# Placing feed-forward steps by readiness, a tile-by-tile first block, and squares that follow residual chunk pairs

## The diff under test

It has four parts. `merge`: while a main step is free, a side step that has PE work is also taken if the model lets it start more than `slack` (0.15 us) before the main step could. The first block of every phase goes tile by tile (all pairs of chunks of one tile, then the next tile), and the blocks of phases 2 to 7 are 6, 8 and 8 chunks in place of 8, 8 and 6. The squares of a norm become four steps of two chunks each, and a square behind a feed-forward waits for the residual chunks that it reads (`("xm", l, t, c + 1)`) and not for the whole tile (`("x", l, t)`). In the mixers the squares of the feed-forward norm stand among the last residual steps (`weave`; `ns[0]`, `ns[1]`).

```diff
--- before.py
+++ after.py
@@ -456,13 +456,21 @@
         free = qm and all(n in have for n in qm[0].need)
         pick = None
         if heads:
-            if not free:
-                pick = heads[0] if len(heads) == 1 else min(heads, key=lambda s: (max(dry(s, False), now), s.seq))
-            elif max(P.at["dve"], P.at["act"]) <= now + behind:
+            if free and max(P.at["dve"], P.at["act"]) <= now + behind:
                 for s in heads:
                     if dry(s, False) <= now + slack:
                         pick = s
                         break
+            if pick is None:
+                cand = []
+                for s in heads:
+                    t = max(dry(s, False), now)
+                    if not free or P.work > 0.0:
+                        cand.append((t, s.seq, s))
+                if cand:
+                    t, _, s = min(cand)
+                    if not free or t + slack < dry(qm[0], False):
+                        pick = s
         if pick is None:
             assert free, (qm and qm[0].need, [q[0].need for q in lanes.values() if q])
             pick = qm.popleft()
@@ -632,7 +640,7 @@
         gring = Ring(P, [s[:, :] for s in gslots])
 
         def blocks_of(p):
-            sizes = {1: (6, 8, 8), 8: (6, 6, 6, 4)}.get(p, (8, 8, 6))
+            sizes = (6, 6, 6, 4) if p == 8 else (6, 8, 8)
             return [(sum(sizes[:i]), g) for i, g in enumerate(sizes)]
 
         def plan_ffn(p, l):
@@ -716,13 +724,7 @@
                 for c in cs:
                     mm(got["b"][:, 0:n], onesb[:, :], hT[:, c, t0:t0 + n], start=(c == 0), stop=(c == NCH - 1))
 
-            def s1():
-                sq(0)
-                sq(2)
-
             def s2():
-                sq(4)
-                sq(6)
                 got["b"] = banks.get()
                 ones(range(0, 4))
 
@@ -733,7 +735,15 @@
                 act(rs[:, 0:n], rs[:, 0:n], AF.Exp, scale=-0.5)
                 banks.put(got["b"])
                 got["rs"] = rs
-            return [Step(s1, need, urgent=True, lane=lane), Step(s2, lane=lane), Step(s3, lane=lane)]
+            return [Step(lambda c=c: sq(c), [("xm",) + k[1:] + (c + 1,) for k in need], lane=lane) for c in (0, 2, 4, 6)] + [
+                Step(s2, lane=lane), Step(s3, lane=lane)]
+
+        def weave(body, tail):
+            at = len(body) - 4
+            out = body[:at + 2]
+            for i in range(2):
+                out += [tail[i], body[at + 2 + i]]
+            return out + tail[2:]
 
         def norm_steps(t, gbase, need=(), give=(), lane=0):
             t0, n = STS[t]
@@ -822,7 +832,7 @@
                 abs_ = {(pr, t): [x for jj in range(2) for x in ab(bi, c0, pr, jj, t, t == tiles[-1] and jj == 1)]
                         for pr in range(g // 2) for t in tiles}
                 ys = {(m, t): yy(bi, g, m, t, t == tiles[-1] and (m % 2 == 1),
-                                 [("x", l, t)] if final and m == NCH - 1 else ())
+                                 ([("xm", l, t, m)] + [("x", l, t)] * (m == NCH - 1)) if final else ())
                       for m in range(NCH) for t in tiles}
                 if p == 8 and final:
                     for t in tiles:
@@ -839,7 +849,10 @@
                         steps += abs_[pr, SAMPLE]
                     steps += [ys[m, SAMPLE] for m in range(NCH)]
                     continue
-                order = [(pr, t) for pr in range(g // 2) for t in tiles]
+                if bi == 0:
+                    order = [(pr, t) for t in tiles for pr in range(g // 2)]
+                else:
+                    order = [(pr, t) for pr in range(g // 2) for t in tiles]
                 for o_ in order:
                     steps += abs_[o_]
                 if final:
@@ -1035,8 +1048,11 @@
             steps = []
             for t in HALVES[half]:
                 need = [("x", l - 1, t)] if l > 0 else []
-                steps += pool_sample_steps(l, need) if t == SAMPLE else pool_prompt_steps(l, t, need)
-                steps += norm_steps(t, V_FFN + l * 8, give=[("fn", l, t)])
+                ns = norm_steps(t, V_FFN + l * 8, give=[("fn", l, t)])
+                if t == SAMPLE:
+                    steps += pool_sample_steps(l, need) + ns
+                else:
+                    steps += weave(pool_prompt_steps(l, t, need), ns)
             if half == 1:
                 steps.append(pool_out(l // 2))
             return steps
@@ -1366,15 +1382,19 @@
                 st(A.get("r1"), lane=PR)
                 st(es[6], lane=SS)
                 st(Bu.get("w1"), lane=BA)
+                ns = [None] * 3
+                if Bu and Bu["h"] == 3:
+                    ns = norm_steps(Bu["t"], V_FFN + l * 8, give=[("fn", l, Bu["t"])], lane=BA)
+                    steps.append(ns[0])
                 st(es[7], lane=SS)
                 st(A.get("tr"), lane=PR)
                 st(Bu.get("w2"), lane=BA)
+                steps.extend(ns[1:2] if ns[1] else [])
                 st(A.get("a"), lane=PR)
                 st(N.get("g2"), urgent=True, lane=PR)
                 st(Bu.get("w3"), lane=BA)
                 st(A.get("d"), lane=PR)
-                if Bu and Bu["h"] == 3:
-                    steps.extend(norm_steps(Bu["t"], V_FFN + l * 8, give=[("fn", l, Bu["t"])], lane=BA))
+                steps.extend(ns[2:] if ns[2] else [])
             return steps
 
         FA = Area(0)
@@ -1429,10 +1449,10 @@
             l, half = p // 2, p % 2
             if p == 0:
                 ps = pool_steps(0, 0)
-                each = 3 + NCH + 4 + 5
+                each = 6 + NCH + 4 + 8
                 p0, p1, p2 = ps[:each], ps[each:2 * each], ps[2 * each:]
-                side[p] += input_steps(0) + p0[:3] + input_steps(1) + p1[:3]
-                side[p] += p0[3:4] + [Step(pump_all, urgent=True)] + p0[4:] + p1[3:]
+                side[p] += input_steps(0) + p0[:6] + input_steps(1) + p1[:6]
+                side[p] += p0[6:7] + [Step(pump_all, urgent=True)] + p0[7:] + p1[6:]
                 side[p] += input_steps(SAMPLE) + p2[:1] + p2[1:]
                 continue
             if p == 1:
```

## The computation

```python
def rmsnorm(x, g):
    y = x * lax.rsqrt(jnp.mean(x * x, axis=-1, keepdims=True) + EPS)
    return y * g

def swiglu(h, w1, w3, w2):
    return (jax.nn.silu(h @ w1) * (h @ w3)) @ w2

for i in range(DEPTH):                       # 4
    h = rmsnorm(x, norm_mix[i])
    if i % 2 == 0:
        y, c = pool_mixer(h, ...)            # windows 2, 4, 8, 16, then a 256x256 matmul per group
    else:
        y, S = gla_mixer(h, ...)             # q|k|v|r projections, chunked recurrence, w_o
    x = x + y
    x = x + swiglu(rmsnorm(x, norm_ffn[i]), ffn_w1[i], ffn_w3[i], ffn_w2[i])
return rmsnorm(x, norm_final), ...
```

## Baseline

| | |
|---|---|
| time before, median of 3 runs | 2894.46 us (2888.89 to 2896.44) |
| the profiled execution's own time | 2892.66 us |
| span of its slowest core (core 1) | 2891.1 us |
| PE busy | 2779.9 us, 96% of the span |
| DVE, ACT, POOL busy | 1620.3, 1071.2, 440.6 us |
| chain that ended last | PE 90%, DVE 4%, ACT 2%, DMA 2% |
| PE waiting for DVE writing hT (line 584; all but a little at the start) | 35.3 us |
| PE waiting for DVE writing hT (line 594; the norms' products) | 22.4 us, 19 times |
| PE waiting for ACT writing hT (line 577; the norms' squares) | 17.6 us, 28 times |
| granted TensorE clock, mean | 0.974 |

### Profiler output for the unedited kernel

How to read it: one execution, slowest core, us unless ns; L and a number is a source line. 1 busy time by engine, 2 the same in 40 slices (tenths; PEclk the granted TensorE clock), 3 DMA queues, 4 the chain that set the end, 5 groups by cost and what they waited for, 6 DMA issues and landing times.

```text
span 2891.1 us, 40307 instructions; the slowest of 8 cores (2874.9 to 2891.1 us)
## 1 busy us (share of the span) xinstructions
PE 2779.9 (96%) x16192; PEld 1433.8 (50%) x16192; DVE 1620.3 (56%) x2770; ACT 1071.2 (37%) x1747; POOL 440.6 (15%) x623
## 2 busy tenths in 40 slices
PE   3789999999989999999999999999998999999998
PEld 2355545555535555544444555545544555556445
DVE  2753675566565666477447324656567565743333
ACT  2322435343465444133123214434356444414003
POOL 3111221121111111132112110111111110001110
PEclk7799999999989999999999999999999999999999
DMA  8049364778564556455654554568765464445661
GB/s 144 21 80 125 52 80 56 134 108 118 103 106 68 68 69 94 59 73 73 81 66 59 79 70 55 73 114 128 109 110 100 61 82 53 54 58 111 90 83 67
DMA packets 408598, 241.05 MB, mean 83 GB/s; under 512 B 44958, under 2 KB 398654, under 8 KB 408380
## 3 DMA queue, kind: packets, MB, share of 16 engines
q0 software_dynamic: 365936, 181.70, 50.6%
q1 hardware_dynamic: 42044, 56.50, 6.1%
q10 hardware_dynamic: 432, 0.29, 0.0%
HBM read 392.20 MB, written 28.83 MB: 146 GB/s over the span
## 4 chain that ended last, share of the span: by engine, by line
PE 90%; DVE 4%; ACT 2%; DMA 2%; issue 1%; POOL 0%; SPq 0%; ACTq 0%; DVEq 0%
PE ps L562 90%; DVE hT L594 1%; DMA arena<-xin 1%; DVE arena L599 1%; ACT hT L577 1%; DMA ngs<-arena 1%; ACT arena L577 1%; DVE xT L594 1%; DVE arena L594 1%; ACT L577 0%; DVE gb L584 0%; ACT rstd L577 0%; SPq L614 0%; DVE arena L584 0%; POOL fslot L614 0%
## 5 line engine op out<-in xcount | busy, mean ns | idle before, releaser
L562 PE MATMUL ps<-hT,fslot 128*128 128x512 bf16 (+1 forms) x7040 | 1359.6, 350 | 23.2 <-DVE hT L594 20.2
L562 PEld LDWEIGHTS ps<-hT,fslot 128*128 128x128 bf16 x7040 | 633.6, 99 | 687.7 <-DVE hT L594 44.2
L562 PE MATMUL ps<-gb,fslot 128*128 128x512 bf16 (+1 forms) x3376 | 649.0, 349 | 3.0 <-DVE gb L584 2.7
L577 ACT ACTIVATE fth<-ps 128x512 f32<-128x512 f32 (+1 forms) x440 | 231.7, 531 | 883.1 <-PE ps L562 807.1
L584 DVE TENSOR_TENSOR gb<-fth,ps 128x512 bf16<-128x512 f32 (+1 forms) x440 | 266.1, 607 | 494.6 <-PE ps L562 468.3
L614 POOL DMA_DIRECT2D fslot<-ffn_w x270 | 234.8, 871 | 1640.1 <-PE ps L562 1609.3
L562 PEld LDWEIGHTS ps<-gb,fslot 128*128 128x128 bf16 x3376 | 302.5, 98 | 320.3 <-issue 5.8
L584 DVE TENSOR_TENSOR xT<-ps,xT 128x512 f32<-128x512 f32 (+1 forms) x576 | 325.4, 607 | 134.0 <-PE ps L562 133.7
L577 ACT ACTIVATE arena<-arena 128x256 f32<-128x256 f32 (+4 forms) x432 | 215.7, 533 | 350.3 <-DVE arena L599 116.4
L562 PE MATMUL ps<-hT,gslot 128*128 128x512 bf16 (+1 forms) x1440 | 289.2, 351 | 38.9 <-DVE hT L584 35.3
L577 ACT ACTIVATE arena<-ps 128x512 f32<-128x512 f32 (+5 forms) x410 | 211.0, 538 | 302.1 <-PE ps L562 274.3
(11 more groups left out here) (59 smaller groups left out, 1409.0 us busy)
## 6 DMA issues: line engine op xcount, KB each, us to landing
fslot<-ffn_w POOLq DMA_DIRECT2D x234, 512.0 KB, 7.1
gslot<-gla_w_in POOLq DMA_DIRECT2D x32, 512.0 KB, 7.1
arena<-sg_in SPq DMA_DIRECT2D x64, 256.0 KB
ngs<-arena SPq DMA_DIRECT2D x64, 256.0 KB
fslot<-ffn_w POOLq DMA_DIRECT2D x36, 384.0 KB, 6.1
arena<-xin SPq DMA_DIRECT2D x17, 512.0 KB
y<-arena SPq DMA_DIRECT2D x17, 512.0 KB
gslot<-gla_w_in POOLq DMA_DIRECT2D x32, 256.0 KB, 6.4
```

Of the source, the lines that this page charges most:

```text
L562: return P.add("pe", lambda e: e.matmul(out, lhsT, rhs, start=start, stop=stop), reads=[lhsT, rhs], writes=[out], took=max(k, 128) / 2400. ...
L577: return P.add("act", lambda e: e.activation(out, in_, func, bias=bias, scale=scale), reads=reads, writes=[out], took=took)
```

## Measured

Change in run time: -0.69%.

The changed kernel takes 2871.7 us (median of 20 runs) against 2895.36 us for the kernel before (20 runs on the same chips): a ratio of 0.9931, 95% interval 0.9914 to 0.9948, so about 20 us or 0.7% less by the ratio, which is one of means, and 23 us by medians. Ratios, and the medians from here on, leave out the runs in which one die was held at a clearly lower clock; without them the two medians are 2871.3 and 2894.0 us. The profiled execution spans 2865.3 us on its slowest core, 2891.1 us before.

A forecast was written before the change was run, and what follows sets the result against it. TensorE was taken to bound the kernel nearly everywhere, with its idle and low-clock time to win. From 2894.5 us, 38 us won (36 at two phase starts, 2 elsewhere) and 4 us ring cost gave 2860 us, range 2842 to 2886.

The forecast's parts named there:

- The readiness rule: Outside the starts of phases 3 and 7: the new scheduler rule was counted as winning 2 us.
- Where the loss sat: Starts of phases 3 and 7: PE's idle time and time at low clock, together 49.5 us.
- that the tile order alone fills the gaps: Phase 3 start: tile 0's 96 matmuls, 21 us, lie over tile 1's chain, and tile 1's the same over the sample's.
- Squares that shorten the chain: Same phase starts: squares that start earlier shorten the tiles' chains; no size of their own given.
- The size of the gain: Starts of phases 3 and 7: 20 of 26.5 us idle and 16 of 23 us clock won, 36 us.
- The weight ring: Phases 3, 5, 7: first block holds all six slots until its last tile; 2.5 us a phase, 4 us in all.
- way to a slower kernel: Phases 2 to 7: ring stays dry, two landings or 12 us each, 73 us in all, about 2930 us; slower 0.09.

## Afterwards

### Why the time fell, and why by less than was forecast

The forecast was 2860 us (2842 to 2886); measured were 2871.7 us. Direction and range held; the gain was overstated (35 us forecast, 20 to 24 measured), and the reason given for it was half of the true one.

**The main cause.** PE (TensorE) idled and ran at a low clock at the starts of phases 3 and 7, where a half layer's feed-forward waits for a GLA layer and its norm, tile after tile. Idle time (length less PE busy) and clock loss (one less the granted clock, times the length) there, in two stretches of 150 and 130 us, add up to 50.1 us before and 20.7 us after, as means over the six cores of each profile that hold all matmul records: 29.4 us less, 10.7 of idle and 18.7 of clock. Two parts of the change did this together. The tile-by-tile first block alone gave 2897.0 us, no gain (medians over the runs that the ratios count; on that count the two kernels give 2894.0 and 2871.3 us); the whole change with the pair-by-pair order put back gave 2897.3 us, no gain; the whole change with the squares put back gave 2873.4 us, all of it. The tile order provides matmuls that don't depend on the next tile. The readiness rule changes what PE, which works through the order fixed at build time, meets first: GLA steps whose inputs are there go ahead of a main step whose norm isn't, and some of phase 2's output matmuls are left to lie over the first norm.

**Where the loss sat: right.** The forecast took both phase starts from the profile, 49.5 us of idle time and clock on core 1. The times of all kernels tried follow that sum, taken as a mean, in the main: 50.5 and 46.3 us where nothing was gained (2897 us), 41.4 us at 2889.6, 28.4 at 2883.7, 26.5 at 2877.2, 21.0 at 2873.4, 20.7 at 2871.3 us. Where the two part, some of it is idle time elsewhere: outside the two stretches, up to 2700 us, PE idles 71.7 us before, but 77.6 us with the pair order put back.

**The step that failed: that the tile order alone fills the gaps.** It was said that 21 us of tile 0's matmuls lie over the chain of tile 1, and tile 1's over the sample's; what lies over tile 0's own chain was not asked, and the readiness rule was given 2 us, elsewhere. With the tile order alone the waits for the norms around phase 3 on core 1 did fall at tile 1 (7.6 to 3.2 us) and the sample (3.6 to 2.3), but rose at tile 0 (3.5 to 8.8); around phase 7 they fell at the sample (2.5 us to none) and rose at tile 1 (0.8 to 4.1). For the old scheduler a main step was free as soon as its norm had been placed, not when it was done, so PE stood 4.98, 2.16 and 2.34 us before the first matmuls of the three tiles of phase 3. Putting the old rule back into the whole change cost 14 to 18 us (ratios to the kernel before of 0.9979 and 0.9931, medians of 2889.6 and 2871.3 us). The rule counts before and inside the block: in force only in the first blocks of phases 3 and 7 it gave 2883.7 us, only outside them 2877.2 us. Even outside them it acts on the two phase starts: against the old rule throughout, the loss there falls from 41.4 to 26.5 us. On core 1 tile 0 of phase 3 then starts without a wait, behind 32 output matmuls of phase 2; whether that is all of it was not tried.

**Squares that shorten the chain: right only without the rule.** With tile order and the old rule the split squares took the time from 2897.0 to 2889.6 us. With the rule there was other work over the chain, and they changed nothing (2873.4 without, 2871.3 us with them, ratios 0.9927 and 0.9931). The forecast counted them as a help in any case.

**The size of the gain: 36 us were counted as won at the two starts, 29.4 were.** Phase 7 gave 8.1 us of its 18.8 (as means), phase 3 gave 21.3 of 31.3. What is left there are short waits, for the norms' squares and products and for banks that PE shares with the GLA steps.

**The weight ring: priced at 4 us net, it cost 1.2 us** as a mean of the six cores (0.8 us on core 1, at most 3.8 us on one). Of the phases where it was priced (3, 5 and 7) only phase 5 shows it, at 0.5 to 1.2 us on four cores. At the starts of phases 3 and 7 no core waited for weights; on core 1 some 9 us of GLA matmuls stand among the sample's last ones of phase 3, over the load of w2. Where the rule was kept out of the first block of phase 3, PE waited 2.31 us there for one load. So the mechanism is real, and near its price where a part of the change is missing: 2.9 us with the tile order alone, 3.5 us with the old rule put back, 3.3 us with the squares put back. What makes it small in the whole change was not tried.

**What was given back.** Outside those two stretches, up to 2700 us, PE's mean idle time rose from 71.7 to 77.1 us. On core 1 the new waits are for banks held up behind residual additions: 3.20 us at 207.8 us (1.19 us in the kernel before), 2.13 us at 989.6 and at 2337.5 us. The two waits of 2.13 us don't occur in the whole change with the old rule put back; a wait of 3.04 us at 207.9 us does, so that one isn't the rule's alone. Why the steps lie so there was not tried. Together -29.4 + 5.4 us, with about 1 us of clock won elsewhere, make -25 us; the mean span of the same cores fell by 23 us (2884.9 to 2861.8 us).

The forecast's way to a slower kernel, a ring that runs dry in six phases, didn't come: 3.8 us is the most that PE waits for feed-forward weights on any core.

Not run: the rule alone on the kernel before, without split squares. Nor was the tile order tried apart from the new block sizes that came with it; the sizes without the order are in the run with the pair order put back, which gained nothing.

### What to carry to other kernels

When engines work through an order that is fixed beforehand, a change that makes work independent may only move the waits until the scheduler also uses it, as here: ask what stands next in the queue when the dependent step isn't ready. Test parts that may need each other by taking each out of the whole as well as by trying it alone; here either test by itself would have misled, since the tile order alone is worth 0 and taking it out costs everything. And a shorter chain was worth 7 us here while nothing else lay over it, and nothing that shows once other work did.

### What the runs showed of the hardware

The clock gave back more than the idle time did: 18.7 us against 10.7 us at the two phase starts. The sum of idle time does not settle the clock loss. Around phase 3 the changed kernel idles 8.2 us and loses 1.8 us to the clock (means), in waits of at most 1.73 us on any core; the one with the squares back idles 5.8 us and loses 3.8 us, with one wait of 2.6 us on every core. Cores of one profile differ too: in the changed kernel core 3 idles 9.3 us there at a granted clock of 1.00, core 1 6.4 us at 0.98. What sets the clock loss was not worked out.

In the kernel with the rule in force only outside the first blocks of phases 3 and 7, PE's wait of 3.56 us at 888.2 us is followed by a stretch at the lower level. Eight matmuls of 512 columns took 1.89 us before it and 3.59 us after it. Less one matmul's own time (0.39 us at the full clock, 0.60 us for the single one at 890.28), over 7 steps, that is 0.214 and 0.427 us from start to start: the levels of 2.4 and 1.2 GHz. The Trainium skill, "TensorE: Matmul & The Clock Gate", Part 1, gives 215.7 and 426.7 ns for the same; the trace agrees.
